# Final norm of a hybrid streaming encoder step: the turn to tokens as scaled matmuls between the last weight tiles, the norm's root as token columns

**Trace summary.** The page is one execution under the profiler, slowest core; times in us unless marked ns, Lnnn a source line. Parts: engine busy times, 40 slices in busy tenths (PEclk is TensorE's granted clock), DMA queues, the critical chain, the costliest instruction groups (busy, mean ns, idle before and its releaser), DMA issues.

```text
span 1312.3 us, 28402 instructions
## 1 busy us (share of the span) xinstructions
PE 1273.9 (97%) x11517; PEld 1187.0 (90%) x11517; DVE 608.8 (46%) x884; ACT 468.5 (36%) x800; POOL 132.4 (10%) x287
## 2 busy tenths in 40 slices
PE   6899998999999999999999999999999999999996
PEld 3699997888889888889899988979999999999995
DVE  2586666445544554553114544464443343343344
ACT  2673334323332332233324333353332232232234
POOL 4011122122112211220000001000000000000000
PEclk9999998999999999999999999999999999999998
DMA  9432232221211221233762276722322222232212
GB/s 352 152 97 80 80 83 73 70 59 49 87 56 52 68 82 46 64 105 111 259 193 81 82 242 217 253 65 75 87 80 80 81 80 81 82 90 85 81 33 75
DMA packets 176820, 136.80 MB, mean 104 GB/s; under 512 B 4314, under 2 KB 168508, under 8 KB 172408
## 3 DMA queue, kind: packets, MB, share of 16 engines
q1 hardware_dynamic: 172160, 108.88, 28.1%
q0 software_dynamic: 4144, 26.90, 5.8%
q10 hardware_dynamic: 456, 0.16, 0.1%
HBM read 129.99 MB, written 5.93 MB: 104 GB/s over the span
## 4 chain that ended last, share of the span: by engine, by line
PE 93%; ACT 3%; DVE 2%; issue 1%; DMA 1%; POOL 0%; SPq 0%; POOLq 0%; ACTq 0%; DVEq 0%
PE gp L543 76%; PE dp L706 2%; PE gp L567 2%; PE dp L719 1%; PE dp L839 1%; PE dp L649 1%; PE dp L592 1%; DMA x_tok<-in_x_sample 1%; PE dp L685 1%; PE dp L757 1%; ACT o_sq L1087 1%; PE dp L720 1%; PE dp L733 1%; PE dp L748 1%; PE dp L738 1%
## 5 line engine op out<-in xcount | busy, mean ns | idle before, releaser
L543 PE MATMUL gp<-a_hi,w_hi 128*128 128x288 f32 x1856 | 416.0, 306 | 1.4 <-DVE w_lo L1262 1.4
L543 PE MATMUL gp<-a_hi,w_lo 128*128 128x288 f32 x1856 | 396.9, 296 | 0.0
L543 PE MATMUL gp<-a_lo,w_hi 128*128 128x288 f32 x1856 | 396.5, 295 | 0.0
L543 PEld LDWEIGHTS gp<-a_hi,w_hi 128*128 128x128 f32 x1856 | 296.0, 189 | 26.2 <-issue 16.4
L543 PEld LDWEIGHTS gp<-a_lo,w_hi 128*128 128x128 f32 x1856 | 298.7, 189 | 0.0
L543 PEld LDWEIGHTS gp<-a_hi,w_lo 128*128 128x128 f32 x1856 | 298.4, 188 | 0.0
L1262 DVE TENSOR_TENSOR w_lo<-w_raw,w_hi 128x1024 fp32r<-128x1024 f32 x160 | 197.5, 1234 | 142.7 <-ACT w_hi L918 140.6
L1071 ACT ACTIVATE xp<-gp 128x576 f32<-128x576 f32 x112 | 72.8, 650 | 367.2 <-PE gp L543 359.9
L918 ACT ACTIVATE w_hi<-w_raw 128x1024 fp32r<-128x1024 f32 x160 | 168.8, 1055 | 0.0
L543 PE MATMUL gp<-f_hi,w_hi 128*128 128x288 f32 x512 | 109.8, 296 | 0.0
L543 PE MATMUL gp<-f_lo,w_hi 128*128 128x288 f32 x512 | 109.6, 296 | 0.0
(11 more groups left out here) (256 smaller groups left out, 1320.6 us busy)
## 6 DMA issues: line engine op xcount, KB each, us to landing
w_raw<-in_w_in SPq DMA_DIRECT2D x72, 512.0 KB, 3.8
w_raw<-in_w_ff SPq DMA_DIRECT2D x64, 512.0 KB, 4.0
ada_w<-in_ada_w POOLq DMA_DIRECT2D x16, 1024.0 KB, 5.5
ada_w<-in_ada_w SPq DMA_DIRECT2D x8, 1024.0 KB, 19.4
egs<-gate_e SPq DMA_DIRECT2D x9, 512.0 KB, 3.7
w_raw<-in_w_a_out SPq DMA_DIRECT2D x8, 512.0 KB, 3.8
w_raw<-in_w_b_out SPq DMA_DIRECT2D x8, 512.0 KB, 3.8
w_raw<-in_w_o SPq DMA_DIRECT2D x8, 512.0 KB, 5.7
```

Source lines behind the costliest of these rows:

```text
L543: last = T_.matmul(gp[:, 2 * b + h, 0:HALF], wp[:, b, k, :], ap[:, k, h * HALF:(h + 1) * HALF], start=(k == 0 and wp is w_hi and ap is hi) ...
```

**Starting point.**

| what | value |
|---|---|
| time, median of 3 runs | 1314.83 us (1312.69 to 1315.1) |
| profiled execution, its own time | 1314.32 us |
| its span in the profile | 1312.3 us |
| TensorE busy | 1273.9 us (97%) |
| VectorE busy | 608.8 us (46%) |
| ScalarE busy | 468.5 us (36%) |
| GpSimd busy | 132.4 us (10%) |
| TensorE in the chain that ended last | 93% of the span |
| mean granted TensorE clock | 0.993 of full speed |

**Computes.**

```python
x = x + gt2 * (square(relu(hn @ w_ff1)) @ w_ff2)          # w_ff1 (1024, 4096), w_ff2 (4096, 1024)
shf, scf = split(silu(c) @ final_ada_w + final_ada_b, 2)   # one shift and one scale vector for each group
y = x * rsqrt(mean(x * x, axis=-1) + EPS) * final_norm_g * (1 + scf) + shf
# y_prompt is (1, 512, 1024), y_sample is (1, 64, 1024), both float32, rows are tokens
```

**Patch.** While the last weight tiles still run, each finished feature tile of x is turned to tokens by matmuls with x as the stationary operand and a diagonal matrix of the final scale as the moving one, so that the turn applies the scale. The diagonals are made on GpSimd during the feed-forward stage; the shift is written to DRAM as a row, read back into all partitions and added to its bias. The squares are summed with a column of ones, so that the root comes out with tokens on the partitions, one column for each group of 128 tokens. At the end root and shift are applied token-major: three and a half groups of 128 tokens by VectorE in one operation each, the sample and the last half by ScalarE (root) and GpSimd (shift). The turns of `tails` now stand ahead of the last eight weight tiles. Buffers and semaphores are left out here.

```diff
@@ sync
-        for t in range(5):
-            sp.wait_ge(S[("yt_done", "yt_done_v")[t % 2]], t // 2 + 1)
-            dst = t_out["y_p"][0][t * P:(t + 1) * P, :] if t < 4 else t_out["y_s"][0]
-            sp.dma_start(dst, y_tok[0:P if t < 4 else TS, t, :]).then_inc(S["out_done"], 16)
+        for t in range(3):
+            sp.wait_ge(S["y_vec"], t + 1)
+            sp.dma_start(t_out["y_p"][0][t * P:(t + 1) * P, :], z_tok[:, t, :]).then_inc(S["out_done"], 16)
+        sp.wait_ge(S["y_pool"], 1)
+        sp.dma_start(t_out["y_s"][0], z_smp[0:TS, :]).then_inc(S["out_done"], 16)
+        sp.wait_ge(S["y_pool"], 2)
+        sp.wait_ge(S["y_vec"], 4)
+        sp.dma_start(t_out["y_p"][0][3 * P:4 * P, :], z_tok[:, 3, :]).then_inc(S["out_done"], 16)
@@ gpsimd
+        for e in range(2):
+            pool.tensor_tensor(shift[:, e, :], shift[:, e, :], final_b[:, :], ALU.add).then_inc(S["shift_done"], 1)
+        pool.wait_ge(S["mod_done"], 4)
+        for f in range(KT):
+            for e in range(2):
+                pool.tensor_scalar(diag[:, e, f, :], ident[:, :], scales[:, 2, f, e:e + 1], None, ALU.mult)\
+                    .then_inc(S["diag_done"], 1)
...
+        pool.wait_ge(S["y_act"], 1)
+        pool.tensor_tensor(z_smp[0:TS, :], z_smp[0:TS, :], shift[0:TS, 1, :], ALU.add).then_inc(S["y_pool"], 1)
+        pool.wait_ge(S["y_act"], 2)
+        pool.tensor_tensor(z_tok[:, 3, 512:D], z_tok[:, 3, 512:D], shift[:, 0, 512:D], ALU.add).then_inc(S["y_pool"], 1)
@@ tensor
-        for n in range(N_ALL - KT, N_ALL):
-            products(n, n % 2, f_hi[1], f_lo[1], "f_split", KT * 3)
-        total(1)
+        def to_tokens(f):
+            pe.wait_ge(S["tmp_free"], 2 + 10 * KT + f + 1)
+            pe.wait_ge(S["diag_done"], 2 * KT)
+            if f >= 2:
+                pe.wait_ge(S["z_free"], f - 1)
+            for t in range(4):
+                T_.matmul(dp[:, f % 2, t * P:(t + 1) * P], xT[:, f, t * P:(t + 1) * P], diag[:, 0, f, :],
+                          start=True, stop=True)
+            T_.matmul(dp[0:TS, 2 + f % 2, 0:P], xT[:, f, TP:T], diag[:, 1, f, :], start=True, stop=True)\
+                .then_inc(S["z_ready"], 1)
+        def square_sums(b):
+            for t in range(5):
+                rows_n = P if t < 4 else TS
+                last = T_.matmul(gp[0:rows_n, 0, t:t + 1], acc[:, b, t * P:t * P + rows_n], ones[:, 0:1],
+                                 start=(b == 0 and t == 0), stop=(b == 1), skip_group_check=True)
+            last.then_inc(S["tot_done"], 1)
...
-            for f in range(KT):
-                last = T_.transpose(gp[0:rows_n, 2 * (t % 2) + f // 4, (f % 4) * P:(f % 4 + 1) * P],
-                                    y_fm[:, f, t * P:t * P + rows_n], ident[:, :])
+        for n in range(N_ALL - KT, N_ALL):
+            products(n, n % 2, f_hi[1], f_lo[1], "f_split", KT * 3)
+            f = n - N_ALL + KT - 1
+            if f >= 1:
+                if f == 1:
+                    pe.wait_ge(S["tail_sb"], 2)
+                    to_tokens(0)
+                to_tokens(f)
+        pe.wait_ge(S["added"], 2 * (KT - 2))
+        pe.wait_ge(S["bank_free"], N_ALL + 1)
+        square_sums(0)
+        to_tokens(KT - 1)
+        pe.wait_ge(S["squared"], 2 * KT)
+        square_sums(1)
@@ scalar
+        def z_out(f):
+            act.wait_ge(S["z_ready"], f + 1)
+            c = slice(f * P, f * P + P)
+            AC(z_tok[:, :, c], dp[:, f % 2, :].rearrange("p (t j) -> p t j", t=4), ACT.Copy)
+            AC(z_smp[0:TS, c], dp[0:TS, 2 + f % 2, 0:P], ACT.Copy).then_inc(S["z_free"], 1)
...
         for t in range(KT):
             n, b = N_ALL - KT + t, t % 2
             evac(n, b, xp[:, b, 0:T], also="tmp_free", value=n - N_WA + 1)
+            if t:
+                z_out(t - 1)
             squared(t, n, 1)
...
-        rstd(rstd2[:, :], (B0, B1), "ss_all", KT + 2, 1.0 / D).then_inc(S["rstd_done"], 1)
-                AC(y_fm[:, f, c], y_fm[:, f, c], ACT.Identity, scale=scales[:, 2, f, s_:s_ + 1],
-                   bias=mod[:, 3, f, s_:s_ + 1]).then_inc(S["yo_done"], 1)
+        act.wait_ge(S["tot_done"], 2)
+        ch.note(AC(rstd3[:, 0:4], gp[:, 0, 0:4], ACT.Ln, bias=bias[:, 2:3], scale=1.0 / D))
+        ch.note(AC(rstd3[0:TS, 4:5], gp[0:TS, 0, 4:5], ACT.Ln, bias=bias[0:TS, 2:3], scale=1.0 / D))
+        ch.wait()
+        ch.note(AC(rstd3[:, 0:4], rstd3[:, 0:4], ACT.Exp, scale=-0.5))
+        AC(rstd3[0:TS, 4:5], rstd3[0:TS, 4:5], ACT.Exp, scale=-0.5).then_inc(S["rstd3_done"], 1)
+        ch.wait()
+        act.wait_ge(S["rstd3_done"], 1)
+        act.wait_ge(S["z_done"], 1)
+        AC(z_smp[0:TS, :], z_smp[0:TS, :], ACT.Copy, scale=rstd3[0:TS, 4:5]).then_inc(S["y_act"], 1)
+        AC(z_tok[:, 3, 512:D], z_tok[:, 3, 512:D], ACT.Copy, scale=rstd3[:, 3:4]).then_inc(S["y_act"], 1)
@@ vector
-            for q in range(2):
-                TT(y_fm[:, f, c], xT[:, f, c], rstd2[:, c].unsqueeze(1).to_broadcast([P, 4, w]), ALU.mult)\
-                    .then_inc(S["y_norm"], 1)
-            for f in range(Y_ACT, KT):
-                TS_(y_fm[:, f, c], y_fm[:, f, c], scales[:, 2, f, s_:s_ + 1], mod[:, 3, f, s_:s_ + 1],
-                    ALU.mult, ALU.add).then_inc(S["yo_done_v"], 1)
+        dve.wait_ge(S["z_ready"], KT)
+        c = slice((KT - 1) * P, D)
+        dve.wait_ge(S["z_free"], KT - 1)
+        V_.tensor_copy(z_smp[0:TS, c], dp[0:TS, 2 + (KT - 1) % 2, 0:P])
+        V_.tensor_copy(z_tok[:, :, c], dp[:, (KT - 1) % 2, :].rearrange("p (t j) -> p t j", t=4)).then_inc(S["z_done"], 1)
+        dve.wait_ge(S["z_done"], 1)
+        dve.wait_ge(S["rstd3_done"], 1)
+        dve.wait_ge(S["shift_done"], 2)
+        for t in range(4):
+            c = slice(0, D if t < 3 else 512)
+            STT(z_tok[:, t, c], z_tok[:, t, c], rstd3[:, t:t + 1], shift[:, 0, c], ALU.mult, ALU.add)\
+                .then_inc(S["y_vec"], 1)
```

More of the change, by code:

```diff
@@ L139, in build @@
     x_back = sb("x_back", [P, KT, T], at=r_q)
-    y_fm = sb("y_fm", [P, KT, T], at=r_q)
-    y_tok = sb("y_tok", [P, 5, D], at=r_k)
+    z_tok = sb("z_tok", [P, 4, D], at=r_k)
+    z_smp = sb("z_smp", [P, D], at=r_q)
     ident = sb("ident", [P, P])
@@ L200, in build @@
     rstd2 = sb("rstd2", [P, T], at=r_ds + 24576)
+    shift = sb("shift", [P, 2, D], at=r_ds)
+    final_b = sb("final_b", [P, D], at=r_ds + 8192)
+    diag = sb("diag", [P, 2, KT, P], at=r_ds + 12288)
+    rstd3 = sb("rstd3", [P, 5], at=r_ds + 20480)
     tail_rows = [sb(f"tail_rows{g}", [P, P], at=r_ds + 29184 + 512 * g) for g in range(2)]
@@ L209, in build @@
     x_spill = nc.dram_tensor("x_spill", [P, KT, T], F32, kind="Internal").ap()
+    shift_row = nc.dram_tensor("shift_row", [2, D], F32, kind="Internal").ap()
     gate_e = nc.dram_tensor("gate_e", [NCH, 2, H, CH], F32, kind="Internal").ap()
@@ L237, in build @@
             "tmp_free og_done og_hi og_split y_done y_hi y_split squared added f_hi_done f_split",
-            "y_norm yo_done yo_done_v yt_ready yt_done yt_done_v tail_t tail_sb",
+            "shift_out shift_in shift_done diag_done sq_ready3 tot_done rstd3_done z_ready z_free z_done y_half y_act "
+            "y_vec y_pool tail_t tail_sb",
     ):
@@ L263, in vec @@
         return vecs[:, VEC[name][0] + j:VEC[name][0] + j + 1]
-    Y_ACT = 5
-    OUT = (slice(0, 256), slice(256, TP), slice(TP, T))
     block = nc.Block()
@@ L518, in _ @@
             pool.dma_start(fin_w(k), fin_v[:, k, :]).then_inc(S["fin_full"], 16)
+        pool.wait_ge(S["ada_row_sb"], 8)
+        for e in range(2):
+            for j in range(2):
+                pool.dma_start(shift_row[e:e + 1, 512 * j:512 * j + 512], mrow_l[32 * j + e:32 * j + e + 1, :])\
+                    .then_inc(S["shift_out"], 16)
+        pool.wait_ge(S["ada_used"], 3 * KT)
+        pool.dma_start(final_b[:, :], A["final_ada_b"][0:D].rearrange("(o d) -> o d", o=1).to_broadcast([P, D]))\
+            .then_inc(S["shift_in"], 16)
+        pool.wait_ge(S["shift_out"], 64)
+        for e in range(2):
+            pool.dma_start(shift[:, e, :], shift_row[e:e + 1, :].to_broadcast([P, D])).then_inc(S["shift_in"], 16)
+        pool.wait_ge(S["shift_in"], 48)
+        for e in range(2):
+            pool.tensor_tensor(shift[:, e, :], shift[:, e, :], final_b[:, :], ALU.add).then_inc(S["shift_done"], 1)
+        pool.wait_ge(S["mod_done"], 4)
+        for f in range(KT):
+            for e in range(2):
+                pool.tensor_scalar(diag[:, e, f, :], ident[:, :], scales[:, 2, f, e:e + 1], None, ALU.mult)\
+                    .then_inc(S["diag_done"], 1)
         pool.wait_ge(S["tail_sb"], 2)
@@ L526, in _ @@
                 .then_inc(S["caches_out"], 16)
+        pool.wait_ge(S["shift_done"], 2)
+        pool.wait_ge(S["y_act"], 1)
+        pool.tensor_tensor(z_smp[0:TS, :], z_smp[0:TS, :], shift[0:TS, 1, :], ALU.add).then_inc(S["y_pool"], 1)
+        pool.wait_ge(S["y_act"], 2)
+        pool.tensor_tensor(z_tok[:, 3, 512:D], z_tok[:, 3, 512:D], shift[:, 0, 512:D], ALU.add).then_inc(S["y_pool"], 1)
```

(33 more changed lines are left out.)

**After the run.** Slower: a run takes 0.56% more time than it did.

The changed kernel took 1319.93 us (median of 9 runs, 1317.05 to 1325.36) against 1312.68 us for the kernel before on the same chips (1310.45 to 1315.1). The ratio is 1.0056, 95% interval 1.0042 to 1.0071: the change made the kernel slower by about 7.3 us. The profiled execution took 1322.13 us, its span is 1320.3 us.

What follows compares the result with a forecast made beforehand. TensorE was taken to bound the time up to the last product, with a serial tail behind it. The tail gives 9.5 us less, TensorE's turns 4.5 us more, net 5.0 us: 1309.8 us, range 1306.8 to 1313.0 us.

Steps and rivals of the forecast that it cites:

- the tail: From the last product to the end, serial work: 12.1 us instead of 21.6, 9.5 us less.
- the stretch up to the last product: Ahead of the tail, TensorE sets the time, 156 matmuls in 20.81 us without a gap; the change adds 4.5 us.
- The price of a turn: On TensorE before the last product ends: 30 turning matmuls at 0.13 us, 4.0 us; 4.5 us with tails and seams.
- VectorE's passes and GpSimd's adds side by side: After the root: VectorE 4.3 us, to 8.3 us; GpSimd's adds about 2.1 and 1.04 us; with shared memory 8.8 us.
- ScalarE's slack: Beside the products: copies out of PSUM fit where ScalarE and VectorE have slack; no time of their own counted.
- The root: Behind the last product: tile squared at 2.45 us, sums 0.6 us, Ln and Exp 0.9 us, root at about 4.0 us.
- The last store: At the end of the tail: 3.3 us from the last store's issue to the end.
- The forecast's own sentence on the other side: Turns at twice the row's price with broken seams, some 9 us, slowed GpSimd 3 us more: 1317 us; chance of slower 0.04.

**Why the prediction was wrong.**

The main cause of the slowdown is TensorE's added work ahead of the last product: the scaled turns are plain float32 matmuls, which cost 1.43 us for the five that turn one feature tile, and six feature tiles, 8.6 us, are turned in the stream that sets the time. With the turns alone made as transposes (the scale left out) the kernel took 1314.5 us, and the step from one of the last weight tiles to the next fell from 7.83 to 6.93 us; without turns it was 6.40. Together with a wait of 2.24 us on TensorE this outweighs what was won: the tail, from the last product to the end, became 4.1 us shorter, where 9.5 was forecast.

What held. TensorE bounded the stretch up to the last product, and the serial tail behind it could be shortened; it went from 21.6 to 17.5 us. With the turns as transposes (so that the scale is left out), the first turn one weight tile earlier and no adds on GpSimd (so that part of the shift is left out), the stretch from the start of the last eight weight tiles to the end was 10.7 us shorter than in the changed kernel and 3.7 us shorter than in the kernel before, where the forecast had 5.0. The three edits thus take back most of the 12.0 us between forecast and measurement. That this kernel's 1308.95 us stands so near the forecast of 1309.8 us is partly luck: the forecast was counted from 1314.83 us, and beside this kernel the one before took 1312.44 us.

The steps that failed, in the order of their size (forecast and measurement of the same stretch of the profiles; together 11.9 of the 12.0 us from the forecast 5.0 us faster to 7.0 us slower):

1. The price of a turn, forecast 0.13 us for each of 30 matmuls, 4.5 us with seams and the two turns of `tails`: mis-sized. The price was read from transposes, which the profile records as one instruction each, while a plain float32 matmul is recorded as two; the turns of six feature tiles took 8.6 us, 8.8 with `tails`. Miss: 4.3 us. The profile before had the count: 8 records for the 4 matmuls that sum the squares.
2. VectorE's passes and GpSimd's adds side by side, forecast 4.8 us from root to last store with 0.6 us for shared memory: mis-sized, measured 7.5 us. The two engines took turns. VectorE's third pass began at 1311.12 and ended at 1314.48, its first took 1.28 us; GpSimd's add for the sample ran from 1310.02 to 1313.40. Without the adds the passes took 4.34 instead of 7.42 us, and the difference of 3.1 us is what the two adds were forecast to take alone (2.1 and 1.04 us). The Trainium skill (SBUF — State Buffer, Who interferes with whom) says that a VectorE instruction with two inputs in SBUF contends with a GpSimd instruction that reads SBUF, that the ports they share are an exclusive lock, and that the order of issue decides who blocks. This trace agrees: the add began at 1310.02, behind the start of the second pass (1309.93), and the third pass, begun at 1311.12 while the add was under way, took 3.36 us instead of 1.28. Miss: 2.7 us.
3. ScalarE's slack, forecast as enough for the copies beside the products: this step was wrong in kind. Busy time was not the question, order was. In its queue ScalarE came to the copy of the first turn one weight tile before TensorE made that turn and stood still for 7.00 us; behind that copy stood its work on the weights of the next tile but one, and TensorE, which needs them, lost 2.24 us. With the first turn one weight tile earlier and nothing else changed, that wait was gone, the last eight tiles took 59.93 instead of 62.26 us, and the kernel took 1315.9 us. Miss: 2.2 us.
4. The root, forecast 4.0 us behind the last product, took 5.9 us: the turns of two feature tiles and two rounds of sums follow one another on TensorE ahead of it, again as doubled matmuls (1.26 us a round where 0.6 us was counted for all sums). With the turns as transposes alone it stood at 4.6 us. Miss: 1.9 us.
5. The last store, forecast 3.3 us from issue to end, took 4.1 us; the row it was taken from is a store of half the size. That the size is the whole reason is not shown. Miss: 0.8 us.

The forecast's own sentence on the other side, turns at twice the row's price with the stream of weight loads broken at each seam, and GpSimd slowed to twice its row for 1317 us, is nearly what happened; it got a chance of 0.04. The turns did cost 2.2 times the row's price (1.43 us to five times 0.13), but the seams were not the reason: at the same seams the transposes cost 0.53 us. The Trainium skill (FP8 and Floating Point Precision, TensorE Precision Notes) states that a true float32 matmul takes four passes through the array. The rows here do not show four; they show two records for each matmul and 2.7 times the transposes' time (1.43 to 0.53 us). Either that section of the Trainium skill or the 8 records of 4 matmuls in the profile before would have warned against the price of a transpose.

**What to carry to other kernels.**

A turn that also scales is not a transpose with a free multiply: take a matmul's price from a row of the same kind, and compare the count of its records with the count in the program. Before work is called hidden in slack, walk each engine's queue in order at the first and last pass of a pipeline; a copy that waits for a turn one tile too late blocks all that stands behind it. Splitting a last stage over VectorE and GpSimd can cost more than it gives when both read two operands from SBUF: here the adds on GpSimd cost 3.1 us of VectorE's passes. An estimate from VectorE's own rows, a half pass of 0.5 us (4.34 less three of 1.28) and a pass of 1.28 us for the sample, says that it would have done GpSimd's share in 1.8 us; that was not tried.

**What the runs showed of the hardware.**

A wait can cost more than its length. In the kernel with turns in the transpose form alone, TensorE stood idle for 3.14 us and then ran 3.2 us at a granted clock of 0.53 (the 1.2 GHz level of 2.4), 1.6 us on top of the wait. In the changed kernel, after 2.24 us of the same wait, the granted clock stayed at 1.00. Ahead of the wait the changed kernel ran plain matmuls and the other transposes, so the runs do not separate the length of the wait from the kind of work before it.

In the changed kernel the alternation of VectorE and GpSimd is exact to some tenths of a microsecond: GpSimd's add for the sample, issued while VectorE's second pass ran, ended 2.2 us behind that pass, close to the 2.1 us forecast for it alone; its add of 512 elements, issued while the third pass ran, ended 1.1 us behind that pass, close to the 1.04 us of its time alone, and VectorE's half pass ended 0.56 us behind that add.

With the adds away the stores fill the time to the end: the rate held about 410 GB/s and fell to between 86 and 279 GB/s for four slices of 0.38 us, some 2 us behind the issue of the sample's store, which uses 64 partitions. Whether that store's shape or its place before the last one is the cause was not tried.
